# One 24 KB row per partition for an expert's weights, and a scatter that skips its pad rows

## The chip, the cores and the metric

The kernel runs on one core of a Trainium2 chip. TensorE (PE) multiplies, VectorE (DVE), ScalarE (ACT) and GpSimd (POOL) do the work between, SyncE (SP) issues transfers, and 16 DMA engines move data between HBM and the on-chip memory (SBUF), which has 128 partitions. The metric is the device time of one execution in microseconds (us), measured over several runs; a profile is one further execution, recorded by the hardware profiler.

## The reference

An encoder of two layers on 512 tokens of width 1024. Each layer has a mixer (Fourier mixing and attention in the first, spatial gating in the second), a mixture of experts, and layer norms. The change is in the mixture of experts, which is in short:

```python
scores = sigmoid(xt @ router_w)                  # 512 tokens x 64 experts
eidx   = top 8 of scores + router_b, within the 4 best of 8 expert groups
wts    = scores of these 8, normed, x 2.5
for each expert e, for its tokens:
    hb = silu(xb @ w_gate[e]) * (xb @ w_up[e])   # 1024 -> 256
    y  = (hb @ w_down[e]) * wts                  # 256 -> 1024
    routed[token] += y
out = routed + shared expert(xt)
```

All in float32. An expert's three matrices hold 1 MB each.

## The kernel before

Each engine has a program of its own, and semaphores tie them together; the order on each engine is as written. In a layer's expert stage all engines loop over the 64 experts, four to a turn of a hardware loop.

**Weights.** `ring` holds four slots of 24 KB per partition. `load_expert` (L492 to L498) issues three transfers for an expert, gate, up and down, each with 8 KB contiguous per partition. Each adds 16 to the slot's semaphore `slot_full`, 48 per expert (`PER_ITEM`). In the loop (L507 to L511) SP waits until PE's down product of the expert four places back is done (`down_mm`), as that frees the slot. PE waits for all 48 before it begins an expert (L683). `full_value` (L67) works out what the semaphore has to reach, counting that other weights pass through the same slots.

**Tokens.** Each expert has up to NB = 96 places. The index tables name the token of each place; places beyond an expert's count are pads, and they are the highest ones. For the gather (L1539) a pad's index lies out of bounds and is skipped. For the scatter a pad's index is T + p, a row of its own behind the 512 real rows of `acc`, so a pad is written there and never read.

**Compute.** PE does gate and up (L655), 128 columns of tokens being turned by DVE beforehand (`turn_tokens`, L1302). ACT applies silu, DVE multiplies, PE does the down product into two banks (L666), and DVE and ACT each take one half out, scaled by the routing weight, into `ysb` (`half_out`, L1308 and L960). `ysb` has two buffers.

**Scatter.** POOL's loop (L1581) does for each expert: gather the tokens of the expert four places on (three indirect transfers), then scatter. `scatter` (L1560) copies the indices, waits for both halves of `ysb`, and then for the scatter of the expert before (L1569), because two adds into one row of HBM must not be under way together. After that wait `by_rows` (L1523) loads the expert's count into a register and branches to one of three indirect transfers of 96, 80 or 64 rows of 4 KB (`ROW_STEPS`), which add into `acc`.

Experts with more than 96 tokens are left to an overflow path, whose weight loads (L322) the change touches too; with this input no expert has more than 91, so it doesn't run.

Of the kernel before, what the change touches and what calls it, by code (L numbers as in the profile page):

```python
# [12 lines left out]
ALU = mybir.AluOpType  # L13
# [4 lines left out]
P = 128  # L18
D = 1024
T = 512  # L20
NT = T // P
NK = D // P
# [10 lines left out]
E = 64  # L33
FE = 256
FC = FE // P
# [7 lines left out]
DEPTH = 2  # L43


NB = 96
QUADS = E // 4
ROW_STEPS = (NB, 80, 64)
LEVELS = -(-T // NB)
BLOCKS = NB // 32  # L50
SLOTS = 4
SLOT = 3 * D * FE // P
PER_ITEM = 48

SHARED = {2: (0, 1), 3: (2,), 4: (3,), 5: (4,), 6: (5,), 7: (6, 7)}

# [6 lines left out]
def slot_of(item):  # L63
    return item % SLOTS


def full_value(item):  # L67

    return PER_ITEM * (item // SLOTS + 1)


def build(nc, t, out):

    with ExitStack() as ctx:
# [151 lines left out]
        def expert(slot):  # L226
            w = ring[:, slot, :]
            return (w[:, 0:2048].rearrange("p (j f) -> p j f", j=NK),
                    w[:, 2048:4096].rearrange("p (j f) -> p j f", j=NK),
                    w[:, 4096:6144].rearrange("p (c d) -> p c d", c=FC))  # L230
# [85 lines left out]
        def overflow_sp(sp, l):  # L316
            def body(s, e, q):
                with sp.If(q > 0):
                    sp.wait_ge(s["of_sc"], q)
                    sp.sem_inc(sp_tick, 1)  # L320
                sp.nop()
                for dst, name in ((of_gate, "exp_w_gate"), (of_up, "exp_w_up")):  # L322
                    sp.dma_start(dst, t[name][l, bass.ds(e, 1), :, :].rearrange("a (p j) f -> p (a j) f", j=NK))\
                        .then_inc(s["of_w"], 16)
                sp.dma_start(of_down, t["exp_w_down"][l, bass.ds(e, 1), :, :].rearrange("a (p c) d -> p (a c) d", c=FC))\
                    .then_inc(s["of_w"], 16)
                sp.wait_ge(s["of_w"], q * 48 + 48)
                sp.sem_inc(sp_tick, 1)

            sp.wait_ge(down_mm, (l + 1) * E)  # L330
            overflow(sp, l, [("of_w", 48)], body)
# [113 lines left out]
        @block.sync  # L445
        def _(sp):
            def load3(item, parts):
                s = slot_full[slot_of(item)]
                for dst, src in parts:
                    sp.dma_start(dst, src).then_inc(s, 16)  # L450

            def load_x(tt):
                sp.dma_start(xres[:, tt, :], t["x"][0, tt * P:(tt + 1) * P, :]).then_inc(x_in[tt], 16)

            def load_win(it):
                w = t["e_w_in"][0].rearrange("(p j) c -> p j c", j=NK)
                load3(IT_WIN + it, [(rings(IT_WIN + it, a * E_IN, b * E_IN).rearrange("p (j c) -> p j c", c=E_IN),
                                     w[:, 4 * it + a:4 * it + b, :]) for a, b in ((0, 2), (2, 3), (3, 4))])


            load_x(0)
            for a, name in enumerate(("ln_in_g", "ln_in_b")):
                sp.dma_start(lnp[:, a, :], t[name].partition_broadcast(P)).then_inc(lnp_in, 16)
            load_x(1)
            load_win(0)
            load_x(2)
            load_x(3)
            load_win(1)
            load3(IT_DFT, [(rings(IT_DFT, 0, 1024), t["dft"][:, 0:1024]),
                           (rings(IT_DFT, 1024, 2304), t["dft"][:, 1024:2304]),  # L470
                           (wfour.rearrange("p (g d) -> p g d", g=4), t["e_w_fourier"][0].rearrange("g c d -> c g d"))])

            def load_wout(first, name, half):
                w = t[name][0].rearrange("(i p) c -> p i c", p=P)
                it = first + half
                load3(it, [(rings(it, a * D, b * D).rearrange("p (i c) -> p i c", c=D), w[:, 4 * half + a:4 * half + b, :])
                           for a, b in ((0, 2), (2, 3), (3, 4))])

            load_wout(IT_WOUT, "e_w_out", 0)

            sp.wait_ge(aT_mm, 4)
            load_wout(IT_WOUT, "e_w_out", 1)

            def load_shared(item, l):
                g, u, _ = expert(slot_of(item))
                up = t["sh_w_up"][l].rearrange("(p j) f -> p j f", j=NK)
                load3(item, [(g, t["sh_w_gate"][l].rearrange("(p j) f -> p j f", j=NK)),
                             (u[:, 0:4, :], up[:, 0:4, :]), (u[:, 4:8, :], up[:, 4:8, :])])

            load_shared(IT_SH0, 0)  # L490

            def load_expert(l, e, slot):  # L492
                g, u, d = expert(slot)
                for dst, name in ((g, "exp_w_gate"), (u, "exp_w_up")):
                    sp.dma_start(dst, t[name][l, bass.ds(e, 1), :, :].rearrange("a (p j) f -> p (a j) f", j=NK))\
                        .then_inc(slot_full[slot], 16)
                sp.dma_start(d, t["exp_w_down"][l, bass.ds(e, 1), :, :].rearrange("a (p c) d -> p (a c) d", c=FC))\
                    .then_inc(slot_full[slot], 16)  # L498

            def load_experts(l, frees):  # L500

                for u in range(SLOTS):
                    sp.wait_ge(*frees[u])
                    if u == SLOTS - 1:
                        sp.wait_ge(gathered[1], 16 * BLOCKS * (l * E // 4 + 1))
                    load_expert(l, u, slot_of(IT_EXP[l] + u))
                with sp.Fori(1, E // SLOTS) as i:  # L507
                    for u in range(SLOTS):

                        sp.wait_ge(down_mm, i * SLOTS + (l * E + u - SLOTS + 1))  # L510
                        load_expert(l, i * SLOTS + u, slot_of(IT_EXP[l] + u))  # L511

            load_experts(0, [(four_mm, 4), (wout_mm, NT), (wout_mm, NT), (shg_mm, 4)])


            def load_owin(n):
                w, col, dst = t["o_w_in"][0].rearrange("(p j) c -> p j c", j=NK), (1024, 1536, 0, 512)[n], owin(n)
                load3(IT_OWIN + n, [(dst[:, a:b, :], w[:, a:b, col:col + 512]) for a, b in ((0, 3), (3, 6), (6, 8))])

            for n in range(3):  # L520
                sp.wait_ge(down_mm, E - SLOTS + 1 + n)
                load_owin(n)
            overflow_sp(sp, 0)
            sp.sem_inc(counts_read, 1)
            sp.wait_ge(acc_in[NT - 1], 16)
            load_owin(3)
            sp.wait_ge(v_mm, NT)
            load_wout(IT_OWOUT, "o_w_out", 0)
            sp.wait_ge(v_mm, 2 * NT)
            load_wout(IT_OWOUT, "o_w_out", 1)  # L530
            sp.wait_ge(u_mm, 4)
            load_shared(IT_SH1, 1)
            load_experts(1, [(u_mm, 8), (wout_mm, 2 * NT), (wout_mm, 2 * NT), (shg_mm, 8)])
            overflow_sp(sp, 1)
            for tt in range(NT):
                sp.wait_ge(ln_done, 4 * NT + tt + 1)
                sp.dma_start(out[0, tt * P:(tt + 1) * P, :], xres[:, tt, :]).then_inc(out_done, 16)
            sp.wait_ge(out_done, 16 * NT)
# [6 lines left out]
        def _(pe):  # L545
# [35 lines left out]
            def moe(l):  # L581
# [97 lines left out]
                def expert_step(n, u, first=False, second=False, shared=()):  # L679

                    slot = slot_of(IT_EXP[l] + u)

                    pe.wait_ge(slot_full[slot], (n - u) * (PER_ITEM // SLOTS) + full_value(IT_EXP[l] + u))  # L683
                    pe.wait_ge(xgT_done, n + (base + 1))
                    if not first:
                        pe.wait_ge(h_done, n + base)
                    gate_up(n, u)
                    for k in shared:
                        shared_down(k)
                    if not first:  # L690
                        down(n - 1, (u - 1) % SLOTS, second)
# [819 lines left out]
        def _(pool):  # L1511
            step = Steps(pool, pool_step)

            def moe(l):
# [45 lines left out]
                def scatter(n, u, first):  # L1560
# [7 lines left out]
                    if not (first and u == 0):  # L1568
                        pool.wait_ge(scattered[1 - b], (n - u) * 8 + (16 * ((u + 1) // 2) + 16 * (l * E // 2)))  # L1569
                    pool.sem_inc(pool_tick, 1)  # L1570
                    by_rows(n, ROW_STEPS, ROW_STEPS[1:], lambda rows: pool.indirect_dma_start(  # L1571
                        out=acc[l], out_offset=bass.IndirectOffsetOnAxis(ap=idx_cur[0:rows, u:u + 1], axis=0),
                        in_=ysb[0:rows, b, :], in_offset=None, bounds_check=T + NB - 1, oob_is_err=True,
                        compute_op=ALU.add).then_inc(scattered[b], 16))

                for u in range(SLOTS):
                    gather(u, u, True, 0)
# [39 lines left out]
def constants():  # L1617
# [21 lines left out]
    for tt in range(NT):  # L1639
# [16 lines left out]

_INS = ["x", "ln_in_g", "ln_in_b", "e_w_in", "e_w_fourier", "e_q_gain", "e_k_gain", "e_w_out", "o_w_in", "o_b_in",
        "o_v_ln_g", "o_v_ln_b", "o_w_spatial", "o_b_spatial", "o_w_out", "ln_mix_g", "ln_mix_b", "ln_ffn_g", "ln_ffn_b",
        "router_w", "router_b", "exp_w_gate", "exp_w_up", "exp_w_down", "sh_w_gate", "sh_w_up", "sh_w_down"]


# [15 lines left out]
```

## Time and profile before

| | us |
|---|---|
| median of 3 runs (lowest, highest) | 1889.8 (1880.75, 1891.06) |
| the profiled execution | 1889.03 |
| its span, first to last instruction | 1887.1 |
| PE busy | 1753.0 |
| POOL busy | 667.9 |
| DVE busy | 630.7 |
| ACT busy | 245.8 |

The span is what the profile's views divide up; the device time has 1.9 us more around it. Busy times overlap between engines. DMA shares are of 16 engines together, and can read a little over 1, as packets overlap at their edges.

### The profile page before, as it was taken

How to read it: one execution, taken by the hardware profiler on the slowest of the kernel's cores; microseconds unless marked ns; L12 is line 12 of the kernel's file. 1: busy time of each engine (PE TensorE's matmuls, PEld its weight loads, DVE VectorE, ACT ScalarE, POOL GpSimd, SP SyncE). 2: the span in 40 equal slices, each digit the busy share in tenths (PEclk: the TensorE clock that was granted, in tenths of full speed). 3: DMA queues.
4: the chain of work that ended last, by engine and by line, in shares of the span. 5: the costliest groups of instructions: out<-in, count | busy, mean ns of one | idle time of the engine just before them, and what ended most of it. 6: DMA issues, size and time to landing. Idle time of an engine off the chain costs nothing.

```text
span 1887.1 us, 49501 instructions
## 1 busy us (share of the span) xinstructions
PE 1753.0 (93%) x19916; PEld 1188.1 (63%) x19917; DVE 630.7 (33%) x1320; ACT 245.8 (13%) x457; POOL 667.9 (35%) x800
## 2 busy tenths in 40 slices
PE   6999998999999999999939999899999999999991
PEld 4576556667767667677614455666777767677770
DVE  4634353322332223222142244433223222233214
ACT  0045120101111011011102112000011101110110
POOL 0200004445554555544320000444455544545532
PEclk9999999999999999999969999999999999999996
DMA  7440045999999999999941224389999999999983
GB/s 286 112 161 1 22 179 198 328 353 371 386 382 383 351 378 369 369 378 381 346 143 67 89 101 186 142 320 345 365 388 374 384 366 379 365 389 388 373 273 106
DMA packets 102808, 532.14 MB, mean 282 GB/s; under 512 B 19484, under 2 KB 21276, under 8 KB 52816
## 3 DMA queue, kind: packets, MB, share of 16 engines
q1 hardware_dynamic: 65808, 435.58, 57.7%
q0 software_dynamic: 31568, 81.34, 17.1%
q10 hardware_dynamic: 5360, 14.20, 2.1%
q8 instruction: 52, 0.85, 0.2%
q14 instruction: 20, 0.16, 0.0%
HBM read 492.15 MB, written 49.61 MB: 287 GB/s over the span
## 4 chain that ended last, share of the span: by engine, by line
DMA 41%; PE 41%; issue 9%; POOLq 4%; DVE 2%; POOL 1%; ACTq 0%; ACT 0%; DVEq 0%; SPq 0%
PE ps L542 39%; DMA sum<-work 38%; POOLq L1525 3%; DMA xperm<-tokens,work 3%; PE ps L802 1%; PE ps L557 1%; POOL xperm L1550 1%; DVE xres L1120 1%; POOLq L1531 1%; DMA lnp<-in_ln_in_b 0%; DVE work L1109 0%; DVE xres L1123 0%; POOL sum L1571 0%; POOL work L1545 0%; DMA xperm<-sum 0%
## 5 line engine op out<-in xcount | busy, mean ns | idle before, releaser
L542 PEld LDWEIGHTS ps<-work,ring 128*64 128x64 f32 x16384 | 697.2, 141 | 98.4 <-issue 83.4
L542 PE MATMUL ps<-work,ring 128*64 128x96 f32 x16384 | 721.0, 250 | 11.2 <-DVE work L1305 10.0
L542 PE MATMUL ps<-ring,work 128*96 128x512 f32 (+1 forms) x1152 | 526.3, 601 | 6.4 <-DVE work L1313 4.8
L1550 POOL DMA_INDIRECT xperm<-tokens,work x384 | 397.0, 1034 | 198.6 <-POOL work L1545 109.3
L1571 POOL DMA_INDIRECT sum<-work x128 | 188.7, 1474 | 483.5 <-issue 464.5
L542 PEld LDWEIGHTS ps<-ring,work 128*96 128x96 f32 (+1 forms) x1152 | 182.0, 166 | 262.3 <-issue 248.4
L1322 DVE TENSOR_TENSOR work<-work,ps 128x192 f32<-128x192 f32 x128 | 45.3, 354 | 606.0 <-PE ps L542 463.7
L1305 DVE STREAM_TRANSPOSE work<-xperm 128x768 f32<-128x768 f32 x128 | 125.0, 977 | 204.9 <-DMA xperm<-tokens,work 204.9
L965 ACT ACTIVATE work<-ps,work 96x512 f32<-96x512 f32 x128 | 87.5, 684 | 807.8 <-PE ps L542 770.2
L542 PE MATMUL ps<-ring,xT 128*128 128x512 f32 (+1 forms) x384 | 156.2, 565 | 0.3 <-DVE xT L1463 0.3
L1518 POOL DMA_DIRECT2D tokens<-xperm x8 | 4.4, 555 | 395.3 <-ACT xperm L926 395.3
L542 PE MATMUL ps<-xT,ring 128*128 128x512 f32 (+2 forms) x352 | 139.9, 555 | 0.0
L542 PE MATMUL ps<-work 128*96 (+4 forms) x928 | 115.3, 253 | 25.1 <-DVE work L1250 24.9
L1313 DVE TENSOR_SCALAR work<-ps,work 96x512 f32<-96x512 f32 x128 | 94.9, 741 | 103.7 <-PE ps L542 85.9
L542 PEld LDWEIGHTS ps<-ring,xT 128*128 128x128 f32 x384 | 73.3, 193 | 76.2 <-issue 74.1
L542 PEld LDWEIGHTS ps<-work 128*96 128x96 bf16 (+1 forms) x928 | 88.4, 154 | 49.7 <-issue 46.7
L542 PEld LDWEIGHTS ps<-xT,ring 128*128 128x128 f32 x352 | 64.8, 193 | 68.7 <-issue 65.0
L1545 POOL COPY work<-work 128x3 int32 (+1 forms) x128 | 81.3, 635 | 58.3 <-DVE work L1278 58.3
L973 ACT ACTIVATE work<-ps 128x192 f32<-128x192 f32 x128 | 42.4, 331 | 392.1 <-PE ps L542 392.1
L1250 DVE TENSOR_TENSOR work<-work,consts 128x384 bf16<-128x384 f32 x128 | 67.0, 531 | 0.1
L557 PE MATMUL ps<-consts,xres 128*128 128x128 f32 x128 | 20.4, 311 | 47.9 <-DVE xres L1123 47.9
L557 PEld LDWEIGHTS ps<-consts,xres 128*128 128x128 f32 x128 | 18.7, 197 | 53.7 <-DVE xres L1123 33.7
(135 smaller groups left out, 705.9 us busy)
## 6 DMA issues: line engine op xcount, KB each, us to landing
ring<-in_exp_w_gate SPq DMA_DIRECT2D x128, 1024.0 KB
ring<-in_exp_w_up SPq DMA_DIRECT2D x128, 1024.0 KB
ring<-in_exp_w_down SPq DMA_DIRECT2D x128, 1024.0 KB
xperm<-tokens,work POOLq DMA_INDIRECT x384
ring<-in_o_w_in SPq DMA_DIRECT2D x8, 768.0 KB
sum<-work POOLq DMA_DIRECT2D x8, 512.0 KB, 9.7
tokens<-xperm POOLq DMA_DIRECT2D x8, 512.0 KB, 2.9
xperm<-sum ACTq DMA_DIRECT2D x8, 512.0 KB, 5.4
```

The lines of the kernel that those rows point to most:

```text
L542: return nc.tensor.matmul(o, lhsT, rhs, start=first, stop=last)
L557: ins = nc.tensor.transpose(ps[:, 4 + (2 * tt + hf) % 4, k * P:(k + 1) * P], xres[:, tt, j::NK], ident)
L965: nc.scalar.activation(ysb[0:NB, b, 512:1024], ps[0:NB, 5, :], ACT.Copy, scale=w_slot[0:NB, bass.ds(m, 1)]).then_inc(y_act, 1)
L973: nc.scalar.activation(sil[:, b, :], ps[:, 2, 0:FC * NB], ACT.Silu).then_inc(silu_done, 1)
L1250: nc.vector.tensor_tensor(pick[:, b, :, :], bc(rankm[:, :, bass.ds(e, 1)], [P, NT, NB]), bc(iota.unsqueeze(1), [P, NT, NB]), ALU.is_equal) ...
L1305: nc.vector.transpose(xgT[:, b, :, :].rearrange("p j (k s) -> p k j s", s=32), xg[:, u, :, :].rearrange("p k (j f) -> p k j f", f=32)).the ...
L1313: nc.vector.tensor_scalar(ysb[0:NB, b, 0:512], ps[0:NB, 4, :], w_slot[0:NB, bass.ds(m, 1)], None, ALU.mult)\
L1322: nc.vector.tensor_tensor(hT[:, b, :, :], sil[:, b, :].rearrange("p (c s) -> p c s", c=FC), ps[:, 3, 0:FC * NB].rearrange("p (c s) -> p c ...
L1525: count = pool.value_load(cnt_tab[0:1, bass.ds(n, 1)], min_val=0, max_val=T)
L1545: pool.tensor_copy(idx4_cur[:, BLOCKS * u:BLOCKS * (u + 1)], idx4_tab[:, bass.ds(n * BLOCKS, BLOCKS)]).then_inc(idx_cp, 1)
L1550: pool.indirect_dma_start(out=xg[0:rows, u, k, :], out_offset=None, in_=xs[l].rearrange("t (a c) -> (t a) c", a=4), in_offset=bass.Indirec ...
L1571: by_rows(n, ROW_STEPS, ROW_STEPS[1:], lambda rows: pool.indirect_dma_start(out=acc[l], out_offset=bass.IndirectOffsetOnAxis(ap=idx_cur[0: ...
```

## The change

The host joins gate, up and down of each expert along the last axis, partition by partition, into one array `exp_w` of 128 rows of 24 KB. `load_expert` issues one transfer in place of three, and an expert adds 16 to the slot's semaphore; `full_value` sums what the items of a slot add. The scatter is always issued with 96 rows, without the count and the branches; its bound is now the last real row, and an index beyond it is skipped in place of being an error.

```diff
 def full_value(item):
-    return PER_ITEM * (item // SLOTS + 1)
+    return sum(EXPERT_STEP if is_expert(k) else PER_ITEM for k in range(slot_of(item), item + 1, SLOTS))
...
             def load_expert(l, e, slot):
-                g, u, d = expert(slot)
-                for dst, name in ((g, "exp_w_gate"), (u, "exp_w_up")):
-                    sp.dma_start(dst, t[name][l, bass.ds(e, 1), :, :].rearrange("a (p j) f -> p (a j) f", j=NK))\
-                        .then_inc(slot_full[slot], 16)
-                sp.dma_start(d, t["exp_w_down"][l, bass.ds(e, 1), :, :].rearrange("a (p c) d -> p (a c) d", c=FC))\
+                sp.dma_start(ring[:, slot:slot + 1, :], t["exp_w"][l, bass.ds(e, 1), :, :].rearrange("a p c -> p a c"))\
                     .then_inc(slot_full[slot], 16)
...
-                    pe.wait_ge(slot_full[slot], (n - u) * (PER_ITEM // SLOTS) + full_value(IT_EXP[l] + u))
+                    pe.wait_ge(slot_full[slot], (n - u) * (EXPERT_STEP // SLOTS) + full_value(IT_EXP[l] + u))
...
                     pool.sem_inc(pool_tick, 1)
-                    by_rows(n, ROW_STEPS, ROW_STEPS[1:], lambda rows: pool.indirect_dma_start(
-                        out=acc[l], out_offset=bass.IndirectOffsetOnAxis(ap=idx_cur[0:rows, u:u + 1], axis=0),
-                        in_=ysb[0:rows, b, :], in_offset=None, bounds_check=T + NB - 1, oob_is_err=True,
-                        compute_op=ALU.add).then_inc(scattered[b], 16))
+                    pool.indirect_dma_start(
+                        out=acc[l], out_offset=bass.IndirectOffsetOnAxis(ap=idx_cur[0:NB, u:u + 1], axis=0),
+                        in_=ysb[0:NB, b, :], in_offset=None, bounds_check=T - 1, oob_is_err=False,
+                        compute_op=ALU.add).then_inc(scattered[b], 16)
...
+    arrays["exp_w"] = np.concatenate([np.reshape(inputs[n], (DEPTH, E, P, 2 * D))
+                                      for n in ("exp_w_gate", "exp_w_up", "exp_w_down")], axis=-1)
```

On POOL, one scatter of the loop, from its copy of the indices on; `sum` is `acc`, L1525 is the load of the count and L1531 the branches. Before:

```order
L1564 COPY work<-work 96x1
L1569 REGISTER_ALU
L1525 ISA
L1525 TENSOR_LOAD work
L1525 ISA x2
L1531 COMPARE_AND_BRANCH
L1571 DMA sum<-work 608x1024
L1531 UNCONDITIONAL_BRANCH
L1531 COMPARE_AND_BRANCH
L1571 DMA sum<-work 608x1024
L1531 UNCONDITIONAL_BRANCH
L1571 DMA sum<-work 608x1024
```

And now, up to the copy of the next gather's indices (L1544):

```order
L1563 COPY work<-work 96x1
L1568 REGISTER_ALU
L1570 DMA sum<-work 608x1024
L1541 REGISTER_ALU
L1544 ISA
L1544 COPY work<-work 128x3
```

The count, the branches and two of the three forms of the scatter are gone; the gather that follows stands where it stood.

On SP, one expert of the loop; the ISA row works out the address. Before:

```order
L510 REGISTER_ALU
L495 ISA
L495 DMA ring<-in_exp_w_gate 128x2048
L495 DMA ring<-in_exp_w_up 128x2048
L497 DMA ring<-in_exp_w_down 128x2048
```

And now:

```order
L509 REGISTER_ALU
L496 ISA
L496 DMA ring<-in_exp_w 128x6144
L509 REGISTER_ALU
L496 ISA
```

Three issues became one of three times the row; nothing was moved past anything else.

## Rows read from the trace of the kernel before

**Rows 1.** The page: PE's busy time and share, and the DMA engines' share in 40 slices.
```profile
PE 1753.0 (93%) x19916; PEld 1188.1 (63%) x19917; DVE 630.7 (33%) x1320; ACT 245.8 (13%) x457; POOL 667.9 (35%) x800
...
DMA  7440045999999999999941224389999999999983
```

**Rows 2.** The page: the chain that ended last, by engine and by line.
```profile
DMA 41%; PE 41%; issue 9%; POOLq 4%; DVE 2%; POOL 1%; ACTq 0%; ACT 0%; DVEq 0%; SPq 0%
PE ps L542 39%; DMA sum<-work 38%; POOLq L1525 3%; DMA xperm<-tokens,work 3%; PE ps L802 1%; PE ps L557 1%; POOL xperm L1550 1%; DVE xres L1120 1%; POOLq L1531 1%; DMA lnp<-in_ln_in_b 0%; DVE work L1109 0%; DVE xres L1123 0%; POOL sum L1571
```

**Rows 3.** Busy times by stretch, loops of both layers; last three: clock, DMA share, GB/s.
```profile
500.00:600.00 100.00, 97.37 (x1425) 70.29 (x1424) 30.34 (x65) 10.15 (x20) 51.12 (x62) 1.00 1.02 384
...
700.00:800.00 100.00, 96.21 (x1416) 71.03 (x1415) 29.89 (x64) 10.15 (x20) 51.05 (x63) 0.97 0.99 369
...
1600.00:1700.00 100.00, 96.96 (x1418) 70.53 (x1416) 29.90 (x64) 10.09 (x20) 50.56 (x61) 0.98 1.01 376
```

**Rows 4.** The chain in time, second layer's loop: start, length, what.
```profile
1643.82 9.08 DMA sum<-work
...
1694.12 6.73 DMA sum<-work
...
1790.93 8.61 DMA sum<-work
```

**Rows 5.** The chain in time, the end of the second layer's loop.
```profile
1825.76 4.91 DMA sum<-work
...
1830.83 0.07 issue
1830.90 0.30 POOLq L1525
1831.23 0.15 POOLq L1525
...
1831.67 0.11 issue
1831.81 0.76 issue
1832.57 4.65 DMA sum<-work
```

**Rows 6.** By stretch: weights alone, a scatter among weights, a scatter alone.
```profile
641.40:643.20 1.80, 1.80 (x17) 0.92 (x14) 1.16 (x2) 0.00 (x0) 1.06 (x1) 1.00 1.02 432
644.90:646.20 1.30, 1.30 (x20) 0.73 (x20) 0.41 (x1) 0.44 (x1) 1.20 (x2) 1.00 1.06 321
1833.90:1837.90 4.00, 4.00 (x93) 3.78 (x88) 0.17 (x1) 0.33 (x1) 0.30 (x2) 1.00 0.51 66
```

**Rows 7.** PE in time: gate and up (x128), down (x8), slot table (x16, x4).
```profile
645.47 5.51 PE L542 MATMUL ps<-work,ring 128*64 128x96 f32 x128
650.91 3.67 PE L542 MATMUL ps<-ring,work 128*96 128x512 f32 x8
654.51 5.51 PE L542 MATMUL ps<-work,ring 128*64 128x96 f32 x128
...
663.46 0.84 PE L542 MATMUL ps<-work 128*96 x16
664.16 0.81 PE L542 MATMUL ps<-work,tok_all 128*128 128x384 bf16 x4
664.90 0.31 PE L542 MATMUL ps<-work,ring 128*64 128x96 f32 x2
```

**Rows 8.** SP: its waits (total, times, longest), and two issues in time.
```profile
SPq L495 <- PE ps L542: 1255.7, 124, 135.3
...
655.18 0.39 SPq L495 DMA_DIRECT2D ring<-in_exp_w_up  x1
655.66 0.38 SPq L497 DMA_DIRECT2D ring<-in_exp_w_down  x1
```

**Rows 9.** DVE's transposes, by line: busy, mean ns, idle time before and its releaser.
```profile
L1305 DVE STREAM_TRANSPOSE work<-xperm 128x768 f32<-128x768 f32 x128 | 125.0, 977 | 204.9 <-DMA xperm<-tokens,work 204.9
```

More of the change, by code:

```diff
@@ L53 @@
 PER_ITEM = 48
+EXPERT_STEP = 16
 SHARED = {2: (0, 1), 3: (2,), 4: (3,), 5: (4,), 6: (5,), 7: (6, 7)}
@@ L64, in slot_of, with is_expert @@
     return item % SLOTS
+def is_expert(item):
+    return any(first <= item < first + E for first in IT_EXP)
 def full_value(item):
-    return PER_ITEM * (item // SLOTS + 1)
+    return sum(EXPERT_STEP if is_expert(k) else PER_ITEM for k in range(slot_of(item), item + 1, SLOTS))
 def build(nc, t, out):
@@ L321, in body @@
                 sp.nop()
-                for dst, name in ((of_gate, "exp_w_gate"), (of_up, "exp_w_up")):
-                    sp.dma_start(dst, t[name][l, bass.ds(e, 1), :, :].rearrange("a (p j) f -> p (a j) f", j=NK))\
-                        .then_inc(s["of_w"], 16)
-                sp.dma_start(of_down, t["exp_w_down"][l, bass.ds(e, 1), :, :].rearrange("a (p c) d -> p (a c) d", c=FC))\
-                    .then_inc(s["of_w"], 16)
+                w = t["exp_w"][l, bass.ds(e, 1), :, :].rearrange("a p (i c) -> p (a i) c", c=2 * D)
+                for i, dst in enumerate((of_gate, of_up, of_down)):
+                    sp.dma_start(dst.rearrange("p j f -> p (j f)").unsqueeze(1), w[:, i:i + 1, :]).then_inc(s["of_w"], 16)
                 sp.wait_ge(s["of_w"], q * 48 + 48)
@@ L492, in load_expert @@
             def load_expert(l, e, slot):
-                g, u, d = expert(slot)
-                for dst, name in ((g, "exp_w_gate"), (u, "exp_w_up")):
-                    sp.dma_start(dst, t[name][l, bass.ds(e, 1), :, :].rearrange("a (p j) f -> p (a j) f", j=NK))\
-                        .then_inc(slot_full[slot], 16)
-                sp.dma_start(d, t["exp_w_down"][l, bass.ds(e, 1), :, :].rearrange("a (p c) d -> p (a c) d", c=FC))\
+                sp.dma_start(ring[:, slot:slot + 1, :], t["exp_w"][l, bass.ds(e, 1), :, :].rearrange("a p c -> p a c"))\
                     .then_inc(slot_full[slot], 16)
@@ L1658 @@
         "o_v_ln_g", "o_v_ln_b", "o_w_spatial", "o_b_spatial", "o_w_out", "ln_mix_g", "ln_mix_b", "ln_ffn_g", "ln_ffn_b",
-        "router_w", "router_b", "exp_w_gate", "exp_w_up", "exp_w_down", "sh_w_gate", "sh_w_up", "sh_w_down"]
+        "router_w", "router_b", "sh_w_gate", "sh_w_up", "sh_w_down"]
 def kernel(**inputs):
```

## The prediction

> **What bounds the kernel now.** I read the page's engine shares first: PE is busy 93% of the span, and the slices of DMA stand at nines through the middle of each half [rows 1]. So two resources are nearly full at once. Second, the chain that ended last: 41% of it is PE and 38% one transfer, the scatter `sum<-work` [rows 2]. Third, three stretches of 100 us from the expert loops: PE 96 to 97 us busy, and a DMA share of 0.99 to 1.02 at 369 to 384 GB/s [rows 3]. The transfer engines have no free time there; PE has 3 us in a hundred.
>
> Fourth, the chain in order of time: 16 scatters from 1643.82 to 1790.93 follow each other without a gap for other work, 147.11 us / 15 = **9.81 us per expert**, each 6.7 to 9.1 us from issue to landing [rows 4]. A scatter adds into rows that the one before it may have touched, so POOL waits for that one to land. At the end of the layer, with no weights left to load, the same scatter lands in 4.65 to 4.91 us [rows 5]: about 3.3 us of the 8 are queueing behind weights.
>
> Fifth, PE's own need per expert: a gate-and-up block starts at 645.47, the next at 654.51, 9.04 us; with the slot table, which comes every fourth time, the following one starts 10.39 us later [rows 7]. The mean is 9.04 + 1.35/4 = **9.4 us**. That is the floor if transfers stop mattering; 9.81 - 9.4 = 0.4 us an expert is the most that can be had in the loop.
>
> **What a transfer engine does per expert.** A stretch with weights alone moved 432 GB/s [rows 6], 27 GB/s for each of 16 engines: an 8 KB row takes 0.303 us, an expert's 3 MB 7.28 us. In a stretch where a scatter runs among weights the rate falls to 321 GB/s [rows 6]; that is what one 8 KB weight row to one 4 KB scatter row gives when the latter takes (12288 B / 20.1 GB/s) - 0.303 = 0.31 us. In the tail, without weights, a share of 0.51 of 4 us x 16 engines for 64 rows gives 0.51 us [rows 6]. I take 0.33, near the loaded figure, as the loop is loaded. The routing of this input (worked out from the reference) gives at most 64 tokens to 62 of the 128 experts, 65 to 80 to 59, more to 7 and at most 91: the steps of 64, 80 and 96 rows make 9360 rows, 4.57 per engine and expert, against 8192 real ones. Budget: 7.28 weights + 4.57 x 0.33 = 1.51 scatter + 0.61 gather (64 rows of 4 KB at 27 GB/s) = 9.4 of 9.81; the rest I leave as it is.
>
> **The change part by part.**
> One transfer instead of three: the same bytes. SP saves two issues of 0.38 us [rows 8]; SP waits 1255.7 us for PE in total [rows 8], so this buys nothing. Two completion marks fewer: at most 0.02 us. PE waited for all three parts before, so a later first part harms nothing. The 24 KB row itself: 0.91 us per engine, as three of 0.303; bounds -0.02 and, if long rows ran no faster than the loop's mean [rows 3] (376 GB/s, 1.05 us a row), +1.1. I take 0, the pure-weight stretch being the nearest row.
>
> POOL's count load and branches: between the wait's end at about 1830.83 and the branch's end at 1831.81 the chain holds 0.98 us of them; 0.76 us of issue follow and stay [rows 5]. The lag from landing to issue falls from 1.90 to 0.92 us. But the wait that comes next is for engines that are full already, so in the loop I count it at 0; its bounds are 0 and -0.4, PE's floor. At each layer's end, where three scatters run alone, it is worth 3 x 0.98.
>
> The rows: a scatter is now always 96 descriptors, six per engine, of which those beyond the real tokens move no row. How much that saves hangs on which engine gets which row, and no row of the trace tells. Dealt in order, six neighbours to an engine, the pads, which are the highest slots, all fall on the last engines: with 64 tokens ten engines hold six real rows each and five hold none. The busiest engines then do 6 rows where they did 4.57: +1.43 x 0.33 = **+0.47 us**. Dealt round, each does 4.0: -0.57 x 0.33 = **-0.19 us**. A weight transfer is done when its slowest engine is done, so the busiest counts. I take dealing in order: a share of consecutive descriptors is the plain way to cut a list, while steps of 64 and 80 gave each engine the same count either way. For the tail, two rows more (at 0.51) and 0.98 less cancel: 0.
>
> The Trainium skill, DMA: Bandwidth & Descriptors, section "Why a DMA increments its semaphore by 16 and not by 1", says that a transfer of 96 partitions uses all 16 engines, and that in some copies each engine gets an equal run of partitions, so that a count that isn't full leaves the last engine short. No run here shows it for a scatter. By it the +0.47 holds; without it the sum keeps both ends.
>
> A scatter among 24 KB rows: every weight row that gets ahead of the scatter's or between them now costs it 0.91 instead of 0.303 us. The chain without weights is 0.92 lag + 2.7 fixed (4.7 [rows 5] less four rows of 0.51) + 6 x 0.33 = 5.6 us; with k long rows it is 5.6 + 0.91 k. Today's queueing of 3.3 us is 3.6 long rows by bytes: 8.9 us, under the 10.28 that the busiest engines need. From k = 5.1 the chain decides. There are only eight long rows per expert and engine, since PE frees one slot per expert, and some pass while no scatter is there. Ends: 0, and at k = 6 +0.8 us. I take +0.07, near 0, because the bytes that pass a scatter today are the nearest row.
>
> DVE waits 204.9 us for gathered tokens at its transposes [rows 9], ahead of its half of the output in its queue; the gathers, too, stand among longer rows. This lies in the same +0.07 and its upper end.
>
> Sum: +0.47 + 0.07 = +0.54 us for the 61 experts of each layer whose scatters run under load, 122 x 0.54 = **+66 us**. The profiled execution took 1889.03 us (span 1887.1 and 1.9 around it), 0.8 under the median of the three. Forecast 1889 + 66 = **1955 us**, with its own range of 1915 to 1995 (T of 10.0 to 10.7).
>
> **Rivals.**
> B, rows dealt round, or so that no engine holds more than four or five: the engines need 9.81 - 0.19 = 9.6 us and the shorter lag can be used. -0.2 to -0.4 x 122 = -24 to -49, and -6 for the tails: 1834 to 1859, 1850 us as its figure. For it: the lag is on the chain in all its length [rows 5], and PE's floor leaves just this much. Against it: it needs an arrangement that a consecutive cut doesn't give.
>
> C, the long rows win: the scatter's six rows and its mark each let one whole weight row pass, k = 6, 11.1 us per expert, (11.1 - 9.81) x 122 = +157: 2046 us. For it: the 321 GB/s of the mixed stretch fits one to one [rows 6]. Against it: weights fill only 7.3 of 11 us, so some scatters meet none, and a longer period feeds fewer. It decides once five of an expert's eight rows fall on its scatters.
>
> The Trainium skill, DMA: Bandwidth & Descriptors, section "Queues, rings and completion order", has an engine go round its queues packet by packet, a whole packet at a time. The mixed stretch agrees at 8 KB; by that rule alone C's 2046 would be the sum.
>
> D, balance: rows dealt round give 0.2 us, long rows take 0.2 back; within 9 us of before.
> E, pads are moved after all: six rows everywhere, so the busiest engines do as in my forecast; 1955 us, and told apart by bytes alone.
>
> **Chances.** Forecast with E 0.50, B 0.20, C 0.19, D 0.08, something else 0.03 (split between faster and slower). B reaches from 1834 to 1870, C from 1995 to 2157. The range of 1850 to 2050 leaves out about half of B and under half of C. 0.5% (9 us) is about what a measurement tells from no change: faster 0.22, same 0.08, slower 0.70.
>
> **What would show it.** In the profile after: 256 weight rows fewer per expert in the hardware queue (32,768 in all), bytes of the software queue down by about 4.8 MB (pads skipped; unchanged if E). Landing to issue near 0.9 us. Scatter to scatter 10.2 to 10.6 us in the middle of the loops and PE's idle time there up to 8% (forecast); 9.4 to 9.6 (B); 11 and more, with scatters landing in 10 us and the DMA share well under 1 (C). At a layer's end a lone scatter should take longer than 4.7 us if it is dealt in order, about 5.5, and the same or less if dealt round. The forecast is wrong if the loop's period doesn't rise, or if it rises with lone scatters as fast as before.

## The result, and the profile after

The changed kernel takes 2022.8 us (median of four runs, 2018.5 to 2027.0) against 1885.9 for the kernel before (four runs beside it): a ratio of 1.073, 95% interval 1.068 to 1.077. The forecast was 1955 us; the range, 1850 to 2050, holds the time, but only because it reached towards rival C, whose 2046 us is nearer. The forecast's own range, 1915 to 1995, doesn't hold it, so for the mechanism that was forecast the hit is luck. The profiled execution took 2026.66 us, its span is 2024.8, 137.7 us more than before.

First the page of after: engines, then DMA engines in 40 slices, then the two large transfer queues (packets, MB, share of 16 engines), q1 the weights, q0 POOL's gathers and scatters.

```profile
PE 1788.0 (88%) x19916; PEld 1212.7 (60%) x19917; DVE 626.5 (31%) x1320; ACT 245.3 (12%) x457; POOL 663.7 (33%) x800
...
DMA  6520058979999988999951224689889999988973
...
q1 hardware_dynamic: 28944, 435.56, 54.0%
q0 software_dynamic: 34496, 76.59, 15.8%
```

The same two queues before:

```profile
q1 hardware_dynamic: 65808, 435.58, 57.7%
q0 software_dynamic: 31568, 81.34, 17.1%
```

The edit did what it says. Queue q1 has 36,864 packets fewer for the same bytes, 288 per expert: 256 because a whole row is one packet, and 32 because two transfers fewer need 32 completion marks fewer (the trace's transfer records have 4096 packets of 4 bytes fewer on q1). Queue q0 moves 4.75 MB less, so pads are skipped and rival E is out. Each of the 96 places still makes a packet: q0 has 2928 more, 12,288 less the 9360 rows of before, and the records show the 4096 pads as packets of 8 bytes. The page's sum of HBM writes misleads here: it rises from 49.61 to 61.60 MB, by 2928 rows of 4 KB, as if the pads had been written. PE's share is down (88% against 93% in [rows 1]), and eights have come into the slices of DMA: neither of the two resources that seemed to bound the kernel is full now.

Busy times of after by stretch, same columns as [rows 3]:

```profile
500.00:600.00 100.00, 92.38 (x1314) 67.78 (x1311) 25.95 (x54) 9.12 (x18) 44.42 (x56) 0.93 0.93 340
700.00:800.00 100.00, 85.89 (x1189) 62.60 (x1189) 25.10 (x51) 8.78 (x17) 44.45 (x55) 0.90 0.90 335
1600.00:1700.00 100.00, 90.29 (x1269) 64.99 (x1268) 28.10 (x62) 9.12 (x18) 45.16 (x56) 0.93 0.89 322
```

PE idles 8 to 14 us in a hundred, DMA's share is 0.89 to 0.93 at 322 to 340 GB/s, and the granted clock has fallen to 0.90 to 0.93. So waiting sets the time, and neither resource does.

The scatters wait for each other. POOL's issues in time, the first and the last of 33 in the second layer's loop (start, length, what, the idle time before):

```profile
1571.97 1.51 POOL L1570 DMA_INDIRECT sum<-work  x1 [4.06 <-issue]
...
1926.43 1.50 POOL L1570 DMA_INDIRECT sum<-work  x1 [4.43 <-issue]
```

354.46 us / 32 = **11.08 us per expert**, where [rows 4] gave 9.81. The instructions of that line, over the whole execution:

```profile
DMA to landing us min/median/max: 5.1/10.2/16.3
```

Before, the same answer is 4.6/8.1/10.2. And the chain in time at the end of the layer, which answers to [rows 5]:

```profile
1952.13 12.85 DMA sum<-work
...
1972.27 5.04 DMA sum<-work
...
1977.56 0.71 issue
1978.27 5.22 DMA sum<-work
```

From one landing (1977.31) to the next issue is 0.96 us, as the prediction had it (0.92). A lone scatter takes 5.04 to 5.39 us here, 4.65 to 4.91 before. The sum of the two is the period: median landing 10.2 + lag 0.96 = 11.2 us, against 11.08 measured; before, 8.1 + 1.90 = 10.0 against 9.81. By that the scatters form the path in both kernels. (For after, the chain of [rows 2] can be followed back from the end only to 1915.62, as half of the scatters' landings have no record; 10.2 is the median of the other 64.)

Last, a wait that was small before. Waits of after (who, for whom: us in total, times, longest), and under them PE in time at one of them:

```profile
DVE work L1304 <- DMA xperm<-tokens,work: 267.8, 42, 13.7
PE ps L541 <- DVE work L1249: 121.0, 24, 11.5
```

```profile
661.28 0.61 PE L541 MATMUL ps<-work 128*96 x4 [4.04 <-DVE work L1249]
661.75 1.44 PE L541 MATMUL ps<-work,tok_all 128*128 128x384 bf16 x4
663.12 7.21 PE L541 MATMUL ps<-work,ring 128*64 128x96 f32 x128
670.26 3.67 PE L541 MATMUL ps<-ring,work 128*96 128x512 f32 x8
673.86 5.51 PE L541 MATMUL ps<-work,ring 128*64 128x96 f32 x128
```

DVE's transposes wait for gathered tokens (267.8 us, [rows 9] had 204.9). DVE's choice of the next experts' tokens (L1249) is queued behind them, and PE's slot table, every fourth expert, waits for that choice. Before, this wait of PE was 24.9 us. PE's idle time has grown by 103 us in all (236.8 against 134.1), and 96 of them lie here. The gate-and-up block after it takes 7.21 us instead of 5.51, as the clock has dropped.

### The profile page after: what moved, and what is told of

The parts are those of the page before. It is cut to its first block and busy times, and to the rows that moved or that the text cites. A ratio compares the mean times of both kernels' runs of the same rounds, so it can differ in the third digit from the quotient of the medians.

```text
span 2024.8 us, 48194 instructions
## 1 busy us (share of the span) xinstructions
PE 1788.0 (88%) x19916; PEld 1212.7 (60%) x19917; DVE 626.5 (31%) x1320; ACT 245.3 (12%) x457; POOL 663.7 (33%) x800
## 3 DMA queue, kind: packets, MB, share of 16 engines
HBM read 492.15 MB, written 61.60 MB: 273 GB/s over the span
## 5 line engine op out<-in xcount | busy, mean ns | idle before, releaser
L541 PEld LDWEIGHTS ps<-work,ring 128*64 128x64 f32 x16384 | 717.0, 144 | 105.1 <-issue 105.1
L541 PE MATMUL ps<-work,ring 128*64 128x96 f32 x16384 | 740.8, 254 | 12.4 <-DVE work L1304 11.2
L1549 POOL DMA_INDIRECT xperm<-tokens,work x384 | 390.9, 1018 | 196.8 <-POOL work L1544 108.4
L541 PE MATMUL ps<-work 128*96 (+4 forms) x928 | 117.6, 257 | 121.0 <-DVE work L1249 121.0
L1304 DVE STREAM_TRANSPOSE work<-xperm 128x768 f32<-128x768 f32 x128 | 124.5, 973 | 267.8 <-DMA xperm<-tokens,work 267.8
L1544 POOL COPY work<-work 128x3 int32 (+1 forms) x128 | 84.1, 657 | 64.3 <-DVE work L1277 64.3
L1249 DVE TENSOR_TENSOR work<-work,consts 128x384 bf16<-128x384 f32 x128 | 66.8, 530 | 0.1
```

The costliest lines, as they stand in the source:

```text
L541: return nc.tensor.matmul(o, lhsT, rhs, start=first, stop=last)
L1249: nc.vector.tensor_tensor(pick[:, b, :, :], bc(rankm[:, :, bass.ds(e, 1)], [P, NT, NB]), bc(iota.unsqueeze(1), [P, NT, NB]), ALU.is_equal) ...
L1304: nc.vector.transpose(xgT[:, b, :, :].rearrange("p j (k s) -> p k j s", s=32), xg[:, u, :, :].rearrange("p k (j f) -> p k j f", f=32)).the ...
L1544: pool.tensor_copy(idx4_cur[:, BLOCKS * u:BLOCKS * (u + 1)], idx4_tab[:, bass.ds(n * BLOCKS, BLOCKS)]).then_inc(idx_cp, 1)
L1549: pool.indirect_dma_start(out=xg[0:rows, u, k, :], out_offset=None, in_=xs[l].rearrange("t (a c) -> (t a) c", a=4), in_offset=bass.Indirec ...
```

## The experiments

The kernel before ran beside each; its medians lay at 1890.1 (first four kernels), 1890.9 (next four) and 1885.1 us (last two). Theory L says that long rows cost, theory D that the dealing of 96 rows costs (the prediction's rival D, a balance of both, is another). A landing is the time from a scatter's issue until all its rows have landed.

| | us | ratio, 95% interval | scatter landing, median us |
|---|---|---|---|
| rows of 24 KB alone | 2026.2 | 1.065 to 1.078 | 9.4 |
| skipping scatter alone | 1912.4 | 1.010 to 1.017 | 9.1 |
| changed, dealt round | 1986.5 | 1.046 to 1.056 | 8.3 |
| changed, transposes last on DVE | 1995.3 | 1.050 to 1.060 | 10.2 |
| changed, three rows of 8 KB | 1913.3 | 1.009 to 1.014 | not recorded |
| changed, six rows of 4 KB | 1934.3 | 1.022 to 1.026 | 8.5 |
| before, skipping scatter dealt round | 1846.6 | 0.974 to 0.978 | 8.5 |
| before, count loaded early | 1851.2 | 0.978 to 0.982 | 8.4 |
| changed, dealt round, transposes last | 1934.2 | 1.022 to 1.031 | 9.4 |
| changed, dealt round, two rows of 12 KB | 1876.5 | 0.994 to 0.999 | 8.9 |

**The two halves apart.** First run: the joined rows with the scatter of before.

```diff
-                    pool.indirect_dma_start(
...
-                        in_=ysb[0:NB, b, :], in_offset=None, bounds_check=T - 1, oob_is_err=False,
...
+                    by_rows(n, ROW_STEPS, ROW_STEPS[1:], lambda rows: pool.indirect_dma_start(
...
+                        in_=ysb[0:rows, b, :], in_offset=None, bounds_check=T + NB - 1, oob_is_err=True,
```

> The joined 24 KB rows alone, with the scatter of before (count, branches, 64/80/96 rows). Theory L (long rows: each weight row that passes ahead of or between rows of a scatter or gather costs 0.91 us in place of 0.303): the loss is here; the changed kernel's +137 us or more, as the 0.98 us of count and branches are on the chain again: 1990 to 2110 us, scatters of the loop landing in 9 us and more. Rival D (the loss comes from the 96 rows dealt six neighbours to an engine): within 10 us of before, 1876 to 1896.

2026.2 us: the whole loss comes with the long rows. Median landing 9.4 + lag 1.9 = 11.3 us, nearly the changed kernel's period again.

Second run: the skipping scatter with the three transfers of before.

```diff
-                    by_rows(n, ROW_STEPS, ROW_STEPS[1:], lambda rows: pool.indirect_dma_start(
...
+                    pool.indirect_dma_start(
...
+                        in_=ysb[0:NB, b, :], in_offset=None, bounds_check=T - 1, oob_is_err=False,
```

> The skipping scatter of 96 rows alone, with the three 8 KB transfers of before. Theory L: no loss, 1850 to 1895 us, as 0.98 us per expert leaves the chain of scatters. Rival D: +0.47 us for each of 122 experts, 1940 us (1925 to 1960), DMA share still 0.97 and more in the loops.

1912.4 us, between the two: +22.3. The lag fell from 1.90 to 0.96 us, yet the landing rose by 1.0, so this half does cost something, and neither theory alone is enough. PE now waits for weights, which the lists of before and of the changed kernel don't show:

```profile
PE ps L542 <- DMA ring<-in_exp_w_down: 42.0, 43, 2.2
```

The halves don't add up: +136 and +22 us alone, +137 together.

**Which engine gets which row.** Third run: the changed kernel with places permuted, and the last gather in full.

```diff
-                    by_rows(n, (P, 32), (NB - 32,), lambda rows: block_in(BLOCKS - 1, rows))
+                    block_in(BLOCKS - 1, P)
...
-    c[:, 704:704 + NB] = np.arange(NB)
+    c[:, 704:704 + NB] = np.arange(NB) % 6 * 16 + np.arange(NB) // 6
```

> The changed kernel with the places of an expert permuted, so that the token of rank r stands at place 6 x (r mod 16) + r / 16: six neighbouring places then hold four or five real rows for any expert, and the pads are spread. The last of the three gathers always has 128 indices, since real tokens stand there too. Theory L: little of the loss returns, 2000 to 2030 us. Rival D: four rows per engine in place of six, -0.66 us x 122 = -80: 1930 to 1960 us, and a lone scatter at the end of a layer lands in about 4.5 us in place of 5.1 to 5.4. If rows are not dealt as neighbours, neither moves.

1986.5 us: 36 of 137 come back, which lies between the two expectations. The seventh run makes the same edit in the second run's kernel, with 8 KB rows:

> Kernel before with the skipping scatter, places dealt round as in the third run, and the last gather always with 128 indices; three 8 KB transfers from separate arrays. Rival B of the prediction on its own ground (four rows per engine, shorter lag usable, no long rows): 1834 to 1870 us, scatter landing under 8 us, PE over 97% in the loops. If dealing was not the cost of the skipping scatter: 1905 to 1920.

1846.6 us, faster than before by 2.4%. Rival B's time was right on its own ground, though the scatters land in 8.5 us and not under 8. Against this dealing, neighbours cost the same 96 rows 1912.4 - 1846.6 = 66 us, 0.54 us per expert. The gathers use the same places (992 packets more on q0), so the 66 us hold their change too. PE's wait for weights falls from 42.0 to 1.6 us, which fits the prediction's argument that the busiest engine delays a weight transfer. The lone scatters show the dealing most plainly. The last five experts of layer 2 have 47, 47, 50, 41 and 59 tokens, by the routing. In the chain in time of the ninth run, which has the same dealing:

```profile
1878.74 4.16 DMA sum<-work
...
1883.90 4.11 DMA sum<-work
...
1888.97 4.58 DMA sum<-work
...
1894.51 4.10 DMA sum<-work
...
1899.58 4.55 DMA sum<-work
```

Three rows on the busiest engine (47 / 16, 41 / 16, rounded up) take 4.10 to 4.16 us, four rows (50, 59) 4.55 and 4.58. In the changed kernel the same five take 5.04 to 5.39, 41 tokens no less than 59: there some engine always has six real rows. The Trainium skill, DMA: Bandwidth & Descriptors, section "Why a DMA increments its semaphore by 16 and not by 1", describes equal runs of partitions per engine for some copies; the trace agrees for this scatter.

In the seventh run PE is full in both stretches of the first layer's loop:

```profile
500.00:600.00 100.00, 99.49 (x1458) 71.32 (x1459) 31.98 (x68) 10.83 (x21) 51.39 (x64) 1.00 1.02 389
700.00:800.00 100.00, 100.00 (x1484) 72.03 (x1482) 32.87 (x68) 10.83 (x21) 53.89 (x65) 1.00 1.02 386
```

**The lag.** Eighth run: the kernel before, the count loaded ahead of the waits.

```diff
...
                 def scatter(n, u, first):
                     b = u % 2
+                    count = load_count(n)
                     if not (first and u < 2):
...
-                        compute_op=ALU.add).then_inc(scattered[b], 16))
+                        compute_op=ALU.add).then_inc(scattered[b], 16), count)
```

> Kernel before with the load of the count moved ahead of the scatter's waits; its branches stay behind them, so some 0.45 of the 0.98 us leave the lag. If the chain of scatters sets the period of before (landing 8.1 + lag 1.9 = 10.0 us against 9.92): -0.3 to -0.45 us x 122, 1835 to 1855 us. If the full engines set it, as the prediction counted: 1880 to 1892, and the scatter lands later by what the lag lost.

1851.2 us, 39.6 us faster for a part of the 0.98 us alone. Over the loops of both layers the median lag fell from 1.90 to 1.27 us, and the median landing rose from 8.1 to 8.4: about half of the cut comes back as a later landing. Windows of this run:

```profile
500.00:600.00 100.00, 100.00 (x1501) 72.46 (x1501) 31.83 (x67) 10.96 (x22) 52.92 (x64) 1.00 1.02 386
700.00:800.00 100.00, 100.00 (x1490) 72.04 (x1487) 32.41 (x68) 10.83 (x21) 53.05 (x66) 1.00 1.02 389
```

A DMA share of 0.99 to 1.02 in [rows 3] carried 369 to 384 GB/s; here 1.02 carries up to 389, and the kernel is 2.0% faster. So the share had not shown that the engines left nothing to gain, and the scatters' chain did count.

**The length of a row.** Fifth and sixth run: the changed kernel with its transfer cut into three of 8 KB rows, or six of 4 KB.

```diff
-EXPERT_STEP = 16
+PARTS = 3
+EXPERT_STEP = 16 * PARTS
...
-                sp.dma_start(ring[:, slot:slot + 1, :], t["exp_w"][l, bass.ds(e, 1), :, :].rearrange("a p c -> p a c"))\
-                    .then_inc(slot_full[slot], 16)
+                w = t["exp_w"][l, bass.ds(e, 1), :, :].rearrange("a p (i c) -> p (a i) c", i=PARTS)
+                for i in range(PARTS):
+                    cols = w.shape[2]
+                    sp.dma_start(ring[:, slot:slot + 1, i * cols:(i + 1) * cols], w[:, i:i + 1, :])\
+                        .then_inc(slot_full[slot], 16)
```

> The changed kernel with its one transfer of 24 KB rows cut into three of 8 KB, from the same joined array; the scatter stays as changed. If the length of a row is what costs (theory L): the time of the skipping scatter with separate arrays, 1912 us (1900 to 1925), scatter landing about 9.1 us in place of 10.2. If the joined array, with rows 24 KB apart, costs: about 2020.

> As the run before with six transfers of 4 KB rows. Theory L, by a straight line through 24 KB (2023 us) and 8 KB (1912): 2023 - 111 x 20/16 = 1884 us (1870 to 1912), scatter landing under 9 us. Rival S (short rows move slower by themselves, and the engines are full already): over 1912, up to 1960.

With 8 KB: 1913.3 us, the second run's time within 1 us. Not the joined array costs, nor its rows' distance, but the length of the row that goes as one piece: 2022.8 - 1913.3 = **110 us, 0.90 per expert** (136 us with the scatter of before, in the first run). With 4 KB the straight line fails: 1934.3, not 1884. The waits show what changes. Of the 8 KB run:

```profile
DVE work L1308 <- DMA xperm<-tokens,work: 178.7, 76, 6.2
PE ps L545 <- DMA ring<-in_exp_w: 32.0, 31, 2.2
```

and of the 4 KB run:

```profile
PE ps L545 <- DMA ring<-in_exp_w: 88.7, 73, 2.8
DVE work L1308 <- DMA xperm<-tokens,work: 15.8, 8, 5.6
```

From 24 over 8 to 4 KB, DVE waits 268, 179 and 16 us for gathered tokens, while PE's waits for weights, which the changed kernel's list doesn't show, grow to 32 and 89 us. (With 8 KB rows dealt round, the seventh run, 1.6 of the 32 are left.) So the row length divides the engines' time between the two queues. The expectation's rival S isn't out either: q1 took 57.6% of a span of 1913.0 us with 8 KB rows, 1102 us of each engine, and 59.8% of 1932.2, 1155 us, with 4 KB. Two rows of 4 KB take 2 x 0.159 us in the records, one of 8 KB 0.309 (medians), and each transfer has its marks. So short rows were slower by themselves as well, and no run tells the two apart.

A stretch of the changed kernel shows at what ratio the queues share. Weights alone, then scatter rows among them:

```profile
1606.00:1608.00 2.00, 2.00 (x49) 1.88 (x46) 0.00 (x0) 0.00 (x0) 1.12 (x3) 1.00 1.00 430
1609.90:1612.40 2.50, 2.50 (x26) 1.22 (x25) 0.56 (x1) 0.59 (x1) 1.07 (x2) 1.00 1.09 365
```

The long rows by themselves are no slower than short ones (430 against 432 GB/s in [rows 6]). Mixed one row to one, 24 KB in 0.91 us and 4 KB in 0.33 would be 28,672 B / 1.24 us x 16 = 370 GB/s; 365 is read, where 8 KB rows gave 321 [rows 6], and the records have 27 rows of 4 KB and 30 of 24 KB in the stretch. The Trainium skill, DMA: Bandwidth & Descriptors, section "Queues, rings and completion order", has an engine take a whole packet from each queue in turn; the trace agrees, and rival C stood on it.

But that is only a part of a scatter's wait. The trace's transfer records split it (medians over the loops of both layers). A lone scatter's first row starts 2.0 us after its issue; in the loops it starts after 4.2 us in the kernel before, 4.6 in the second run (8 KB rows), 4.8 in the sixth (4 KB) and 4.65 in the changed kernel. So this part hardly depends on the row length, and what holds the first row back is not shown. From the first row's start to the last row's end the same six neighbours take 3.2 us among 4 KB rows, 4.1 among 8 KB and 4.8 among 24 KB (over 7 for a tenth of the scatters), and 2.7 to 3.0 alone. There the long rows cost.

The tenth run takes 12 KB rows, dealt round (the fifth run's edit with PARTS = 2 on the third run's kernel):

> Joined array and places dealt round (third run), but two transfers of 12 KB rows per expert. By a straight line through 8 KB (1847 us, the run with separate arrays) and 24 KB (1986): 1882 us (1865 to 1900). If a length somewhere above 12 KB decides: 1845 to 1860. If already a row over 8 KB loses the whole: over 1930.

1876.5 us, as the straight line said: with 8, 12 and 24 KB, all dealt round, 1847, 1877 and 1986. Taken against the kernel before that ran beside each (-44.3, -8.5 and +96.4 us) that is 8.9 us per KB, then 8.7: no threshold between 8 and 24 KB.

**The wait of PE for DVE.** Fourth run: the changed kernel, with DVE's transposes behind its other work of the step.

```diff
-                    if turn:
-                        turn_tokens(n + 2, (u + 2) % SLOTS, b)
                     between()
                     if not (first and u == 0):
                         half_out(n - 1, 1 - b, first and u < 3)
+                    if turn:
+                        turn_tokens(n + 2, (u + 2) % SLOTS, b)
```

> The changed kernel with another order on DVE: the choice of the next experts' tokens and the half of the output stand ahead of the transposes that wait for gathered tokens, not behind. Theory R (the loss is the new wait of PE at the slot table for DVE, 121.0 us in 24 waits, behind a late gather): those 121 us go, 1900 to 1935 us. Theory L with the chain of scatters as its path: PE waits at another place, 2005 to 2025 us.

1995.3 us, only 27 of the 121 us that the wait seemed to be worth, and better than theory L allowed. Most of PE's wait for DVE only moved to other outputs:

```profile
PE ps L541 <- DVE work L1249: 55.3, 17, 4.8
PE ps L541 <- DVE work L1321: 36.4, 16, 4.9
PE ps L541 <- DVE work L1312: 31.9, 23, 3.4
```

In its chain that ended last, by engine, transfers now stand for more than half, where [rows 2] had 41%:

```profile
DMA 57%; PE 31%; issue 6%; DVE 2%; POOLq 2%; POOL 1%; ACTq 0%; ACT 0%; SPq 0%; DVEq 0%
```

The third run's kernel has a chain of scatters of 8.3 + 0.96 us and is still slow, so there the other path probably holds it back: PE waits 93.3 us for DVE's choice. The ninth run joins both edits:

> 24 KB rows, places dealt round (third run) and the order on DVE of the fourth run together. With rows dealt round a scatter lands in 8.3 us and the lag is 0.92, so the chain of scatters allows 9.2 us per expert, and yet that kernel took 1986 us. Theory G (what is left is the gather: it lands late behind long rows, the transposes hold up DVE, and PE waits for DVE's choice): 93 us of PE's waits go, 1870 to 1905 us. Rival W (the order on DVE only moves the wait, as in the fourth run): 1955 to 1990 us.

1934.2 us, between G and W. 52 us were DVE's order; then the scatters land later again (9.4 us, +0.96 = 10.4), and the chain, again by engine, has 52% DMA:

```profile
DMA 52%; PE 34%; issue 8%; POOL 3%; DVE 2%; POOLq 1%; ACTq 0%; ACT 0%; SPq 0%; DVEq 0%
```

With 8 KB rows and the same dealing, the seventh run's chain is PE's:

```profile
PE 72%; DMA 20%; issue 3%; DVE 2%; POOL 0%; POOLq 0%; ACTq 0%; ACT 0%; SPq 0%; DVEq 0%
```

So it seems that long rows hold up two paths that lie close to each other, scatter to scatter and gather to transposes to choice to PE. When one is shortened, the other decides.

## Why the prediction came out as it did, point by point

- **What bounds the kernel.** Half missed. The chain of scatters at 9.81 us was read rightly [rows 4], but the DMA share of 0.99 to 1.02 [rows 3] was then taken for engines without free time. A shorter lag alone gave 40 us (eighth run), though half of the cut went into later landings, as full engines would have it.
- **One transfer for three: 0.** Held as far as is shown. The long rows by themselves run at 430 GB/s. No run has one issue with 8 KB rows, so the number of issues isn't measured apart from the length.
- **The lag.** Its size held (0.96 us left, 0.92 said). That it counts nothing in the loop did not: the part that the eighth run cut is worth 0.32 us per expert, within the bound of -0.4 that was named and not taken.
- **The rows dealt in neighbours: +0.47.** The mechanism held, and the lone scatter was 5.04 to 5.39 us where 5.5 was said. The size is measured only against rows dealt round: 0.54 (second and seventh run), which PE's floor may cut short. For that step the prediction's two figures give 0.47 + 0.19 = 0.66, but the 0.19 was too much: it took the mean of 4.0 rows, where the busiest engine counts, and by the routing that one has 4.48. So (6 - 4.48) x 0.33 = 0.50. Against the kernel before, lag and dealing together measure 0.18 (second run), where +0.47 stood in the sum.
- **A scatter among 24 KB rows: +0.07.** This is the step that failed. The mechanism was named, and its size was a thirteenth of what came: 0.90 us per expert (changed kernel against fifth run). The argument was that a scatter lets by the same bytes as today. In its terms, 10.2 us landing less 5.2 alone is 5.0 us, 5.5 long rows of 0.91, where 3.6 had been taken, and past the 5.1 from which the chain decides. It isn't the same number of rows either: the 3.3 us of before are 10.9 rows of 8 KB. The records show why neither count fits. Ahead of a scatter's first row the wait stays about the same at every length, as the argument had it; among its rows it grows, 4.8 us against 4.1 in the second run, with a longer tail. The objection to rival C, that some scatters meet no weights, holds for a quarter of them (first row within 2.3 us of the issue), and wasn't enough.
- **DVE's transposes.** Named as part of the same term, but without the next link, PE's slot table behind DVE's choice. That is 121.0 us of waiting; reordering alone gives back 27 us, and 52 once rows are dealt round. PE's busy time rose by 35 us as well.
- **Rivals.** C's numbers came nearly as worked out: 11.1 us per expert (11.08), a DMA share under 1, scatters landing in 10 us. It was given 0.19; at 2046 it lies 23 us above, the forecast 68 below. Its picture, one whole row let by for each of the scatter's six rows and the mark, is not borne out as drawn, as half of the wait stands ahead of the first row. B is refuted for the changed kernel, and its sum (1850) is met by the seventh run. The prediction's D, balance, is refuted by the result.

By term: lag and dealing came to +22 us (second run) where 57 was forecast, the long rows to +110 (changed kernel against fifth run) where 9 was. The first was forecast too high and the second far too low, so the 68 us by which the forecast missed are two errors that partly cancel. 1889 + 22 + 110 = 2021, against 2022.8 measured.

Two versions beat the kernel before by 2.0 and 2.4%: the count loaded early, and the skipping scatter dealt round, each with 8 KB rows. They can't be joined, as the skipping scatter loads no count, and in the stretches shown PE is full in both. Two things are open: what holds a scatter's first row back by some 2.7 us while weights are loaded, and whether the 24 KB rows' remaining 1934 - 1847 = 88 us would go with more than two buffers between PE and the scatters, which wasn't tried.

## What to carry to other kernels

Where a bulk transfer and small latency-bound transfers share engines, the length of the bulk's rows sets how long each small row waits once its transfer has begun. So don't price that wait by bytes alone, and expect an optimum (8 KB of 4, 8, 12 and 24 here; 4 KB was tried only with rows dealt in neighbours). A DMA share of 1 is no proof that a chain beside it has no slack: test it by shortening the chain. If a scatter skips pads, see which engine they fall to, and spread the real rows.

## What the runs showed that was not expected

Short rows cost too: at 4 KB the weights come late, and 1913 us become 1934. And a wait of PE costs more than its length: after the 4.04 us at 661 the next block runs 7.21 instead of 5.51 us. Around another, of 4.63 us up to 1679.58, the granted clock stands at the lower of its two levels, 1.2 GHz (share 0.50), for a while:

```profile
1676.00:1679.00 3.00, 0.00 (x0) 0.00 (x0) 1.00 (x2) 0.00 (x0) 1.56 (x3) 0.67 0.92 300
1679.00:1682.00 3.00, 2.42 (x16) 1.46 (x17) 1.08 (x2) 0.00 (x0) 0.00 (x0) 0.50 1.06 425
```

PE was idle for all of the first stretch, and worked the second at half speed. The 35 us that PE is busier in the changed kernel, over 24 such waits, would be 1.5 us each, near the 1.7 read at 663; that all 35 come from these waits is an estimate.
